# The loop over three split terms and the loop over four k steps change places in the half-size products

### What is the reference?

```python
h = rmsnorm(x, g)
p = h @ w_in                      # (1088 x 1024) @ (1024 x 9216), float32
hc, b, c, z_a, q, k, v, z_r, g_a, g_r = jnp.split(p, split_at, axis=-1)
...
return x + merged @ w_o, new_buf, s_new
```

### Which lines change?

The two outer loops of a product change places: it goes through all four k steps of the first term, then all four of the second, then of the third. The same 24 matmuls are issued, with the same operands, into the same two pieces of the region; `start` and `stop` name the same first and last steps.

```diff
             def product(l, n, j):

                 r, operand = REGION[j], (B11, B21, T1_, T2_, B22, T3_, T4_)[j]
-                for k in range(4):
-                    for t, (s, b) in enumerate(((s_hi, t_hi), (s_hi, t_lo), (s_lo, t_hi))):
+                for t, (s, b) in enumerate(((s_hi, t_hi), (s_hi, t_lo), (s_lo, t_hi))):
+                    for k in range(4):
                         for at_, n in ((0, WIDE), (WIDE, HALF - WIDE)):
                             i = mm(region(r)[:, at_:at_ + n], s[j][:, k, :], b[operand][:, k, at_:at_ + n],
                                    start=(FRESH[j] and k == 0 and t == 0), stop=(k == 3 and t == 2),
```

### Where does the old version spend its time?

How to read it: one execution, slowest core, us unless ns; L and a number is a source line. 1 busy time by engine, 2 the same in 40 slices (tenths; PEclk the granted TensorE clock), 3 DMA queues, 4 the chain that set the end, 5 groups by cost and what they waited for, 6 DMA issues and landing times.

```text
span 2286.2 us, 40644 instructions
## 1 busy us (share of the span) xinstructions
PE 2264.9 (99%) x17005; PEld 2243.5 (98%) x17005; DVE 1381.9 (60%) x1486; ACT 869.7 (38%) x1366; POOL 904.7 (40%) x603
## 2 busy tenths in 40 slices
PE   7999999999999999999999999999999999999998
PEld 7999999999999999999999999999999999999998
DVE  6776777556663565643476776774566636556434
ACT  6433333344444443322233333334334444333133
POOL 3555665566555300000037556654665551000000
PEclk9999999999999999999999999999999999999999
DMA  8322122234433565554452222223343326656444
GB/s 301 86 67 70 52 76 66 80 122 134 134 104 108 202 227 182 190 164 125 134 173 76 66 62 62 66 66 118 123 134 117 102 88 242 222 194 200 125 152 134
DMA packets 260519, 294.06 MB, mean 129 GB/s; under 512 B 9032, under 2 KB 218224, under 8 KB 260336
## 3 DMA queue, kind: packets, MB, share of 16 engines
q1 hardware_dynamic: 260176, 291.40, 39.4%
q10 hardware_dynamic: 160, 0.05, 0.0%
HBM read 206.84 MB, written 84.57 MB: 127 GB/s over the span
## 4 chain that ended last, share of the span: by engine, by line
PE 94%; issue 2%; DVE 1%; POOL 1%; ACT 1%; DMA 0%; DVEq 0%; ACTq 0%; POOLq 0%
PE ps L1610 61%; PE ps L1652 21%; PE ps L1873 3%; PE ps L1599 2%; PE ps L1661 1%; PE ps L1659 1%; PE ps L1660 1%; PE ps L1756 1%; PE ps L1701 1%; PE ps L1690 1%; POOL s_lo L693 0%; DVE t_lo L1147 0%; PE ps L1672 0%; PE ps L1740 0%; PE ps L1742 0%
## 5 line engine op out<-in xcount | busy, mean ns | idle before, releaser
L1610 PE MATMUL ps<-t_lo,s_hi 128*128 128x288 f32 x3808 | 783.7, 287 | 0.0
L1610 PE MATMUL ps<-t_hi,s_lo 128*128 128x288 f32 x3808 | 780.4, 286 | 0.0
L1610 PE MATMUL ps<-t_hi,s_hi 128*128 128x288 f32 x3808 | 775.5, 285 | 0.6 <-ACT snap L840 0.6
L1610 PEld LDWEIGHTS ps<-t_hi,s_hi 128*128 128x128 f32 x3808 | 581.2, 188 | 1.1 <-issue 1.0
L1610 PEld LDWEIGHTS ps<-t_hi,s_lo 128*128 128x128 f32 x3808 | 581.7, 188 | 0.0
L1610 PEld LDWEIGHTS ps<-t_lo,s_hi 128*128 128x128 f32 x3808 | 579.7, 188 | 0.0
L1180 DVE TENSOR_TENSOR e<-ps,snap 128x544 f32<-128x544 f32 x272 | 195.7, 722 | 498.2 <-PE ps L1610 379.1
L693 POOL TENSOR_TENSOR s_lo<-w_pair,s_hi 128x512 fp32r<-128x512 f32 x136 | 231.3, 1701 | 317.9 <-ACT s_hi L830 317.9
L840 ACT ACTIVATE snap<-ps 128x544 f32<-128x544 f32 x272 | 168.7, 620 | 417.1 <-PE ps L1610 416.7
L830 ACT ACTIVATE s_hi<-w_pair 128x512 fp32r<-128x512 f32 x204 | 127.4, 627 | 161.9 <-PE ps L1610 161.1
L704 POOL TENSOR_TENSOR sA<-w_pair 128x512 f32<-128x512 f32 x68 | 89.2, 1312 | 212.0 <-DVE s_lo L1168 212.0
(11 more groups left out here) (242 smaller groups left out, 3728.0 us busy)
## 6 DMA issues: line engine op xcount, KB each, us to landing
w_pair<-in_w_in_dram SPq DMA_DIRECT2D x136, 512.0 KB, 5.0
w_raw<-in_w_o_dram SPq DMA_DIRECT2D x24, 512.0 KB, 5.2
xs<-x_keep SPq DMA_DIRECT2D x16, 544.0 KB, 6.4
prod_keep<-e SPq DMA_DIRECT2D x16, 544.0 KB, 2.7
v_keep<-e SPq DMA_DIRECT2D x16, 544.0 KB, 6.4
z_keep<-e SPq DMA_DIRECT2D x16, 544.0 KB, 3.8
prod_raw<-prod_keep SPq DMA_DIRECT2D x16, 544.0 KB, 7.8
vT<-v_keep SPq DMA_DIRECT2D x16, 544.0 KB, 7.6
```

The costliest lines, as they stand in the source:

```text
L1610: i = mm(region(r)[:, at_:at_ + n], s[j][:, k, :], b[operand][:, k, at_:at_ + n], start=(FRESH[j] and k == 0 and t == 0), stop=(k == 3 and ...
```

### What were the times without the change?

| | |
|---|---|
| median of 3 runs | 2287.3 us (2286.9 to 2287.32) |
| the profiled execution | 2288.06 us, span 2286.2 us |
| mean granted TensorE clock | 0.998 |
| PE, matmuls | 2264.9 us busy, 99% of the span, 17005 of them |
| PEld, weight loads | 2243.5 us busy, 98%, 17005 of them |
| DVE / ACT / POOL | 60% / 38% / 40% of the span |
| chain that ended last, by engine | PE 94%, issue 2%, DVE 1%, POOL 1%, ACT 1% |
| chain that ended last, PE by line | L1610 61%, L1652 21%, L1873 3%, L1599 2% |

### Faster or slower?

Change in run time: +0.95%.

The changed kernel takes 2308.94 us (median of 4 runs, 2308.89 to 2309.05) against 2287.31 us before (2286.9 to 2288.11): the ratio is 1.0095, with a 95% interval of 1.0083 to 1.0106. It is slower by 21.6 us. The profiled execution took 2308.89 us, its span is 2307.1 us, and the mean granted clock is 0.997 (0.998 before).

A forecast was written before the change was run, and what follows sets the result against it. The prediction took TensorE's own matmul stream to bound the time where the change acts. Its sum was 2287.3 + 0, with 2288.0 us likeliest and a range of 2281 to 2295 us; chance within 0.2% was 0.60.

The forecast's parts named there:

- TensorE's own stream sets the time at this line, without waits: At line 1610, TensorE's 11424 matmuls were said to set the time; waits there come to 0.6 us in the span.
- The work of the line is 5712 steps of 0.248 us: At line 1610, 5712 rows of two matmuls at 0.248 us each were said to take 1418 us.
- The change removes and adds nothing: At line 1610, matmuls, weight loads, pieces and bank alternation stay, only neighbours in time differ; claimed effect 0 on 2287.3 us.
- The same weights in two terms running save nothing: At line 1610, the old order's repeated weights were said to save no load, as every matmul loads its weights anew.
- The strongest way to slower: At line 1610, pace depending on neighbours loses 0.01 us in 952 places, giving 2297 us; slower by over 0.2% had chance 0.24.

### Why was the prediction wrong?

The kernel became slower by 21.6 us (0.95%, 2287.31 to 2308.94 us) because of where the rows of the moving operand start. Such a row is the 544 float32 activations, 2176 bytes or 8.5 times 256, that the two matmuls of one term and one k step stream, so rows of even and odd k steps start at 0 and at 128 modulo 256 bytes. The old order streams three rows at 0, then three at 128; the new order of the same matmuls makes them alternate at every row, and TensorE runs this sequence at a slower pace: 3020 instead of 2973 ns for a product of 24 matmuls, 47 ns x 476 products = 22.4 us. This was shown in both directions: the new order with its rows placed in the old sequence of starts took 2287.08 us, the old order with the new sequence 2308.81 us.

Point by point:

- *TensorE's own stream sets the time at this line, without waits.* Right. Its waits there were 0.6 us before and are 0.4 us after, and the 21.7 us that were lost lie between the first and the last matmul of the line.
- *The work of the line is 5712 steps of 0.248 us (a step being two matmuls), 1418 us.* Right for the kernel before: 2973 / 12 = 247.8 ns, and the line's stages in the two layers took 1416 us. (5712 x 0.248 is 1417; the 1418 comes from 1.49 / 6.)
- *The change removes and adds nothing, since the counts of matmuls and of weight loads, the pieces and the banks stay; so the sum is 2287.3 + 0, and no change is likeliest.* This is the step that failed. The counts did stay (17005 of each kind in both), but the prediction carried the 0.248 us over as if it belonged to the instruction. It belongs to the sequence: the same two matmuls took 251.7 ns a step (3020 / 12) in the new order, and 247.8 ns again in the new order with the old sequence of starts. The granted clock, 0.998 before and 0.997 after, has no part in it.
- *The same weights in two terms running save nothing.* Right, and it is the first rival that a reader would think of. With two terms exchanged in the old order, so that the weights change 12 times in a product and not 8, the kernel took 2287.16 us; with the weights of one k step throughout in the new order, 2309.4 us.
- *The strongest way to slower: the pace depends on neighbours, one short step in six is lost, 952 x 0.01 us, 2297 us.* The kind of mechanism and its direction were right and were seen in the right rows; what of the neighbours counts was not named, and the size was too small. The rows of the timeline are rounded to 0.01 us, and only the shortest step (239 ns) stood out; the steps of before really lay between 239 and 252 ns, and nearly all of them changed: 47 ns in twelve steps, where the prediction had 10 ns in six, 20 in twelve. The range ended at 2295 us and so left out even this rival's own time.

The Trainium skill, on the page "TensorE: Matmul & The Clock Gate", section "Wait — 56ns, not 53.3ns?", gives the distance of back-to-back matmuls at the full clock as the columns over 2.4 GHz and about 2.5 ns more. The trace doesn't agree: by that rule a step would be an estimated 231.7 ns and the same in any order, and it was 247.8 and 251.7 ns; the measurement decides. Every matmul here has a weight load of its own, and no run shows the distance without one.

The Trainium skill's page "SBUF — State Buffer", section "Who interferes with whom", states that TensorE reads the moving operand and the weights through two independent ports. The runs are in line with that: with the weights of one k step throughout, the new order kept its 3020 ns a product and its four distances, and with the moving operand of one k step throughout it took 3000 ns, or 2960 in the first three products of each layer.

What stays open is how the sequence makes the pace. For a product, rows whose starts alternate at every step took 3020 ns, at every second step 3006 and 3014 in turn, at every third 2973. Rows that all start alike took 2960 ns in the first three products of each layer and 3000 ns behind the one wait that TensorE has at this line in each layer, also where later products read the same tiles. So it isn't a fixed price for each change of the start, and for rows that start alike the sequence doesn't settle the pace alone: something that differs on the two sides of the wait counts as well. With alternating starts the pace was 3020 ns on either side of the wait; only the places of the four distances moved by two steps in some runs. What is behind this, no run shows. Nor was it tried whether a longer run, another offset than 128 bytes, or pieces other than 288 and 256 columns, which set where the second matmul of a step starts, do better.

### What carries over to other kernels?

Where matmuls follow one another without a wait, the time of one need not be given by its columns and the clock alone: take the distances from start to start over a whole period of the loop, without rounding, and ask what a reordering does to the sequence of the moving operand's start addresses before calling it neutral. Here a row pitch of 2176 bytes, which isn't a multiple of 256, made the order of the rows count: a loop order that looked equal in work, waits and weights cost about 1% of the kernel, and reading from other starts gave each order the pace of the other. (Those runs read other activations; a layout that keeps the results and has the better pace was not run.) Compare the distances by stage before taking a mean over all: two patterns that are shifted against each other give a mean that neither has. And don't read a stage's length off the busy time of its groups when neighbours of one kind overlap: here it fell from 783.7 to 556.5 us while the stage grew by 21.7.

### What was not expected of the hardware?

- With two pieces of 288 and 256 float32 columns a step took 239 to 256 ns by its place in the sequence, at a granted clock of 0.997 to 0.998, and in the kernels before and after the same place gave the same distance, to about 1 ns, in nearly all products of both layers.
- Rows whose starts alternate between 0 and 128 modulo 256 bytes took 3020 ns a product, three and three 2973. Rows that all start alike took 2960 ns ahead of TensorE's one wait at this line in a layer and 3000 ns behind it.
- Two kernels with different orders, weights and tiles, but the same sequence of starts modulo 256 bytes, agreed in each of twelve distances to 0.1 ns.
- With the weights of one k step throughout, the sum (3020 ns) and the four distances (254, 247, 250 and 256 ns) stayed; behind a wait in the second layer they stood two steps later.
